# A hybrid decoder step: seven row steps per head in the second selection, two per sixteen tokens in the gate stage, three dense products placed earlier

### Which function is being tuned?

```python
def _peer(x, w_q, keys, u_tab, v_tab):
    ...
    q = (xt @ w_q).reshape(-1, PEER_HEADS, 2, PEER_HALF)
    s = jnp.einsum('nhkd,hkmd->nhkm', q, keys).astype(jnp.float32)
    top_s, top_i = lax.top_k(s, PEER_TOPK)                  # 16 of 128, in each half
    ...
    best_s, best_j = lax.top_k(comb, PEER_TOPK)             # 16 of the 256 pairs
    expert = jnp.take_along_axis(cidx, best_j, axis=-1)
    gate = jax.nn.softmax(best_s, axis=-1)
    ...
        act = jax.nn.gelu(jnp.einsum('nd,nkd->nk', xc, u_tab[ec]).astype(jnp.float32), approximate=False)
        return jnp.einsum('nk,nkd->nd', gc * act, v_tab[ec])
```

### What was edited?

The count of row steps per head in the second selection goes from 5 to 7, and per sixteen tokens in the gate stage from 3 to 2. The count at the end of the gate stage is the same (40 + 48 = 56 + 32). Of the dense products 16 to 31, four instead of two run ahead of the wait for the slots, one runs between the transposes of the slots and the wait for their copies, and eleven as before among the one-hot products; the three that ran behind the last one-hot product are gone from there. On ScalarE the GELUs follow their products, and the Exp and GELU of the first row group stand after head 4 and no longer after head 7.

```diff
-AFTER_LATE = AFTER_OUT + 40
-AFTER_HOTS = AFTER_LATE + 48
+AFTER_LATE = AFTER_OUT + 7 * HEADS
+AFTER_HOTS = AFTER_LATE + 32
 
 def after_hot(b):
-    return AFTER_LATE + 3 * b + 3
+    return AFTER_LATE + 2 * b + 2
...
             pe.wait_ge(s["acc_free"], acc.n + 2)
-            dense(PER)
-            dense(PER + 1)
+            for m in range(PER, PER + 4):
+                dense(m)
             pe.wait_ge(s["slots_laid"], 1)
             X, Z = pair()
             turn([((X, Z)[i // 4][:, 128 * (i % 4):128 * (i % 4) + 128], src) for i, src in enumerate(
                 [V(PLB + 128 * i, 128) for i in range(4)] + [rest_ex[:, t, :] for t in range(2)])])
+            dense(PER + 4)
             pe.wait_ge(s["pair_free"], pairs.n + 2)
...
-            for m in range(PER + 2, 2 * PER):
+            for m in range(PER + 5, 2 * PER):
                 dense(m)
-                for q in range(6 * (m - PER - 2), min(6 * (m - PER - 1), TP // 4)):
+                for q in range(6 * (m - PER - 5), min(6 * (m - PER - 4), TP // 4)):
                     one_hots(q)
...
                 pairs.step(2)
+                if hd == 4:
+                    own_acts(0)
...
-            own_acts(0)
             hidden(PER)
             hidden(PER + 1)
             act.wait_ge(s["late_ready"], 1)
             fn(rest_ex, rest_ex, ACT.Exp).then_inc(s["late_exp"], 1)
             act.wait_ge(s["gt2_saved"], 32)
+            hidden(PER + 2)
+            hidden(PER + 3)
...
+                if q == 0:
+                    hidden(PER + 4)
                 if q % 6 == 0:
-                    hidden(PER + 2 + q // 6)
+                    hidden(PER + 5 + q // 6)
...
-            for m in range(PER + 13, 2 * PER):
-                hidden(m)
...
                 if hd < HEADS - 1:
-                    steps(AFTER_OUT + 5 * hd + 5)
+                    steps(AFTER_OUT + 7 * hd + 7)
```

### What does the profiler show before the change?

The page is one execution under the profiler, slowest core; times in us unless marked ns, Lnnn a source line. Parts: engine busy times, 40 slices in busy tenths (PEclk is TensorE's granted clock), DMA queues, the critical chain, the costliest instruction groups (busy, mean ns, idle before and its releaser), DMA issues.

```text
span 3962.1 us, 51206 instructions
## 1 busy us (share of the span) xinstructions
PE 3700.1 (93%) x21387; PEld 3127.0 (79%) x21387; DVE 2459.1 (62%) x4010; ACT 411.8 (10%) x1087; POOL 752.1 (19%) x627
## 2 busy tenths in 40 slices
PE   6899999999997999989995779999999999999998
PEld 4677777777786888877885668888888888888887
DVE  2409930012389998776888857666666666666665
ACT  1010011011000001101004730000000000000000
POOL 1000000000000222232333324322222222222220
PEclk9899999999998999999997889999999999999999
DMA  9565445465354778997887999999999999999996
GB/s 326 215 252 188 163 143 213 171 253 212 118 196 145 261 279 329 421 385 288 317 333 282 362 331 417 421 421 421 421 421 421 419 394 421 421 421 421 421 400 247
DMA packets 207213, 1256.81 MB, mean 317 GB/s; under 512 B 20183, under 2 KB 56015, under 8 KB 56694
## 3 DMA queue, kind: packets, MB, share of 16 engines
q1 hardware_dynamic: 84631, 611.24, 40.1%
q0 software_dynamic: 85360, 613.98, 38.3%
q10 hardware_dynamic: 36992, 28.31, 2.2%
HBM read 1225.96 MB, written 27.85 MB: 316 GB/s over the span
## 4 chain that ended last, share of the span: by engine, by line
PE 37%; DMA 33%; DVE 24%; issue 5%; POOL 0%; ACT 0%; DVEq 0%; SPq 0%; ACTq 0%; POOLq 0%
DMA arena<-peer_v,arena 22%; PE banks L623 21%; PE banks L924 10%; DMA arena<-peer_u,arena 8%; DVE arena L1367 4%; DVE arena L1377 3%; PE banks L646 2%; PE banks L954 1%; PE banks L605 1%; DMA arena<-w_ada 1%; DVE arena L1665 1%; DMA arena<-x_rows 1%; DVE arena L2049 1%; DVE arena L1899 1%; DVE arena L1892 1%
## 5 line engine op out<-in xcount | busy, mean ns | idle before, releaser
L924 PE MATMUL banks<-arena 128*128 128x256 f32 x8192 | 1794.6, 382 | 44.1 <-DVE arena L2073 16.2
L924 PEld LDWEIGHTS banks<-arena 128*128 128x128 f32 x8192 | 1564.8, 192 | 266.7 <-issue 44.3
L623 PE MATMUL banks<-arena 128*128 128x256 f32 (+1 forms) x6432 | 1520.7, 396 | 16.5 <-DMA arena<-w_out 5.8
L623 PEld LDWEIGHTS banks<-arena 128*128 128x128 f32 x6432 | 1218.8, 191 | 279.7 <-issue 17.8
L1377 DVE SCALAR_TENSOR_TENSOR arena<-arena 128x2048 f32<-128x2048 f32 x285 | 670.1, 2351 | 407.4 <-DMA arena<-peer_v,arena 406.9
L553 POOL DMA_INDIRECT arena<-peer_u,arena x288 | 440.9, 1531 | 1731.4 <-DVE arena L1367 1090.0
L1367 DVE SCALAR_TENSOR_TENSOR arena<-arena 128x2048 f32<-128x2048 f32 x288 | 651.7, 2289 | 111.1 <-DMA arena<-peer_u,arena 104.1
L553 POOL DMA_INDIRECT arena<-peer_v,arena x288 | 285.9, 993 | 889.0 <-DVE arena L1377 809.1
L1226 ACT ACTIVATE arena<-banks 128x256 f32<-128x256 f32 x128 | 48.8, 384 | 1461.4 <-PE banks L924 1434.9
L1019 ACT ACTIVATE arena<-banks 128x288 f32<-128x288 f32 (+1 forms) x160 | 63.7, 398 | 1000.3 <-PE banks L623 962.7
L954 PE MATMUL banks<-arena 128*128 128x128 f32 x512 | 88.6, 334 | 51.7 <-DVEq L2052 27.1
(11 more groups left out here) (276 smaller groups left out, 1654.6 us busy)
## 6 DMA issues: line engine op xcount, KB each, us to landing
arena<-peer_ut SPq DMA_DIRECT2D x128, 1024.0 KB, 9.4
arena<-peer_vd SPq DMA_DIRECT2D x128, 1024.0 KB, 9.2
arena<-w_ada SPq DMA_DIRECT2D x96, 1024.0 KB, 7.3
arena<-w_in SPq DMA_DIRECT2D x96, 1024.0 KB, 5.0
arena<-w_out SPq DMA_DIRECT2D x32, 1024.0 KB, 8.9
arena<-peer_wq SPq DMA_DIRECT2D x32, 1024.0 KB, 4.8
arena<-w_proj_b SPq DMA_DIRECT2D x16, 1024.0 KB, 6.4
arena<-w_proj_a SPq DMA_DIRECT2D x16, 1024.0 KB, 8.2
```

Source lines behind the costliest of these rows:

```text
L623: last = mm(out, w, src[:, b, :], start=k == 0, stop=k == len(blocks) - 1)
L924: last = mm(dense_out(m), slab16[j][:, k, :], rows[:, k, :], start=k == 0, stop=k == KD - 1)
```

### How fast was the old version?

| what | value |
|---|---|
| time, median of 3 | 3964.98 us (3960.78 to 3965.38) |
| the profiled execution's own time, its span | 3963.89 us, 3962.1 us |
| TensorE (PE) busy | 3700.1 us, 93% |
| VectorE (DVE) busy | 2459.1 us, 62% |
| ScalarE (ACT) busy | 411.8 us, 10% |
| DMA over the span | 1256.81 MB, 317 GB/s |
| chain that ended last, by engine | PE 37%, DMA 33%, DVE 24%, issue 5% |

### Did it help?

Change in run time: +0.7%.

The changed kernel takes 3987.7 us (median of 4, 3987.32 to 3989.59), beside 3962.88 us for the kernel before in the same runs: a ratio of 1.007, 95% interval 1.0058 to 1.0082, so it is slower by some 25 us. The profiled execution took 3987.77 us, its span 3985.9 us.

A forecast was written before the change was run, and what follows sets the result against it. The prediction took VectorE to bound the second selection and DMA the tail. Its terms, 38 - 18 - 14 = +6 us, gave 3971 us, range 3947 to 3990 us, with a chance of 0.37 for slower by over 0.2%.

The forecast's parts named there:

- The selection, +38 us: Second selection: 16 moved row steps at 2.2 us add 35 us, and waits for rows about 3 us.
- VectorE sets the pace of the selection: Second selection before the change: a head takes 30 us, 26.1 us of them VectorE work, with DMA busy for 0.81.
- The gate stage, -18 us: Gate-matrix stage: shorter blocks could save 35 us, but ScalarE and TensorE then set the pace; half taken, -18 us.
- Reading the gates back, -14 us: After the last gate tokens: without three products only the last gate store, some 7 us, precedes the load; -14 us.
- The products placed ahead cost nothing: Second selection: the three products moved forward cost nothing, since TensorE then waits for VectorE.
- the tail keeps its length: Tail after the gates: held by DMA, share 1.00 at 415 GB/s, so it keeps its length.
- The strongest way to the other side: Selection +35 us without further waiting, gate stage at ScalarE's pace -25, read-back -17: 3958 us.

### Why was the prediction wrong in size?

The forecast was slower by 6 us, as a sum of three terms: 38 us more in the selection, 18 us less in the gate stage, 14 us less for reading the gates back. The kernel was slower by 25 us (3987.7 against 3962.88 us), so the direction was right and the size was not. (A row step is VectorE's work on one gathered expert row for each of 128 tokens. The selection is the stage in which VectorE finds the best experts head by head; after each of its first seven heads it works off a burst of row steps.)

**Main cause.** The 16 row steps that moved from the gate stage into the selection brought 26 us of waiting for gathered rows with them, beside 37 us of work, while the gate stage gave back 21 us and the read-back of the gates 16 us. Seven steps in a row draw on four row buffers: four rows lie ready, and the other three are asked for only when VectorE has given a buffer back. That the waiting came from the steps standing in a row is shown: the same seven steps per head spread as two, two and three over the head took 3945.5 us, 42 us less than the change, with no wait for a row and a selection of 285.7 instead of 326.4 us.

**The selection, +38 us: the step that failed.** The term was 35 us of VectorE work and "about 3 us of waits". The work was right: VectorE's busy time in the stage rose by 37.5 us (207.07 to 244.53). The waits for rows were the error: they rose by 26.2 us (from 11.1 to 37.3 over the stage) and not by 3. The prediction had read that the fifth step of a head waits 1.04 us, and said that the sixth and seventh would wait too; but two more waits of that size in each of seven bursts would already have been 14 x 1.04 = 14.6 us, so its row did not give 3. The row was also one of the shorter ones: the seven waits of the kernel before summed to 11.1 us, 1.6 us each, and 14 more of those would have been 22 us. In the kernel after the fifth steps waited 10.0 us over the seven bursts, the sixth 8.6 us and the seventh 18.7 us. And the prediction counted three buffers where the code has four; that is why one step in a burst of five had waited, and not two.

Why a row comes late has two parts. With the selection's slab loads cut to 16 of 2048 columns the waits of the changed kernel fell from 37.3 to 23.8 us, so 13.5 us of them go with DMA being shared with the slabs. The other 23.8 us lie in the gathers' own round: a buffer given back, GpSimd's issues one behind the other, and the flight of the row. A mean had hidden this: DMA was busy for 0.77 of a head of the kernel after, but in slices it is full for some 25 us, from soon after the first row step on, and has almost nothing to do while VectorE selects.

That VectorE sets the pace of the selection in the kernel before was right, although TensorE was busy for all 30 us of the head from which it was read: TensorE took 28.5 us for its products of a head, ran ahead, and at the end waited 18.2 us for the slots.

**The gate stage, -18 us: right in size.** It was 20.7 us. The term was half of the 35 us of moved work, and the half was a choice and not worked out. VectorE's busy time between the transposes of the slots and the last one-hot products fell by 34.2 us (184.31 to 150.11), and its waits for TensorE's one-hot products rose by 11.9 us, from

```profile
DVE arena L2049 <- PE banks L954: 39.6, 14, 7.1
```

to

```profile
DVE arena L2053 <- PE banks L955: 51.5, 13, 6.4
```

So a third of the work that went away became waiting. ScalarE was busy for 152 of the stage's 201 us; what holds the stage after the change was not tested.

**Reading the gates back, -14 us: right.** It was 15.8 us (33.59 to 17.83). In the chain after the change the last store of gates, 5.81 us in place of the 7 us that were estimated without a row, and the load, 9.29 us, follow the last one-hot product directly; the chain has no product between them:

```profile
2368.60 5.81 DMA gates<-arena
2374.49 9.29 DMA arena<-gates
```

With the new order of products alone it was 11.0 us (33.59 to 22.57), for the last store took 10.48 us there; why that store differs no run shows.

**The products placed ahead cost nothing, the tail keeps its length: right.** The new order of products alone, with the old step counts, took 3946.97 us beside 3960.0 us, with a selection as long as before (263.4 and 263.25 us). The step counts alone took 4002.49 us beside 3960.0 us. So the change holds a gain of 13 us and a loss of 42 us. The tail was 1602.7 us before and 1601.3 us after. That DMA holds it is not shown: its share is 0.99 there, but TensorE is busy for 1565.5 of the 1601.3 us as well.

**The strongest way to the other side** was that the rows would come with no further waiting and the gate stage shrink to ScalarE's pace, for 3958 us. Without any wait the seven steps do better than that: spread, they took 3945.5 us, where the waits that the kernel before had were gone too. But five spread steps took 3936.1 us with the same order of products. Between these two kernels a moved step costs 1.8 us in the selection (28.2 us for 16) and saves 1.1 us in the gate stage (18.3 us for 16).

What stays open: no kernel with a fifth row buffer in the selection was tried, nor one in which VectorE's step leaves GpSimd's issue alone.

### What carries over to other kernels?

Work moved to another stage has to be priced by that stage's own limit: here a step was worth 1.3 us where it was taken away (20.7 us for 16) and cost 3.9 us where it was put (63.1 us for 16). A mean DMA share well under 1 is no sign of room where the transfers can't start; look at the share in slices within one period, and at how many buffers let a transfer start ahead. Count the buffers in the code and check the count against the waits: one wait in a burst of five and three in a burst of seven mean four buffers. When rows from few buffers are used in bursts, spreading the same steps between the other work of the engine can be worth more than moving them elsewhere: with five spread steps per head and three per sixteen tokens the time was the lowest of this study, 0.9932 of the kernel before (0.9909 to 0.9955).

### What did the runs show of the hardware?

A row step on VectorE holds back the issue of GpSimd's gathers. In one head of the kernel after (2031 to 2052 us) the steps of VectorE, from the second on, end at 2035.89, 2038.10, 2040.31, 2043.66 and 2046.60 us (start plus 2.29 us), and the first five gather issues of GpSimd end at 2036.70, 2038.91, 2041.12, 2044.47 and 2047.41 us: 0.81 us after a step's end, every time. The last issue, while VectorE waited for a row, took 0.93 us from start to end. An issue thus lasts 1.91 to 3.05 us beside the steps, and a row whose buffer is given back at one step's end is not asked for until the next step is over. No experiment took this apart from the rest of the gathers' round. The Trainium skill, "SBUF — State Buffer", section "Who interferes with whom", says that a VectorE instruction with two SBUF inputs (SBUF is the on-chip memory of the engines) contends with a GpSimd instruction that reads SBUF, through a shared read interface, and that the later one blocks fully; the trace agrees with such a lock in its 0.81 us after each step's end. That what is held is a read of the gather's issue, no run shows.

TensorE's granted clock fell with its waits. As a mean it was 0.91 in a head of the kernel after (2011.6 to 2050 us), where TensorE waited about 8 us before a score product, against 1.00 in a head of the kernel before, and 0.99 in the selection with five spread steps, where it did not wait; full speed is its level of 2.4 GHz, half of it the other, 1.2 GHz. In that head of the kernel after:

```profile
2017.17 1.23 PE L825 MATMUL banks<-arena 128*128 128x128 f32 x4 [7.44 <-DVEq L1922]
...
2033.11 0.61 PE L825 MATMUL banks<-arena 128*128 128x128 f32 x4
```

The score product behind the wait took 1.23 us, twice the 0.61 us of the one with no wait ahead of it.
